# A two-layer hybrid block on one core: the second attention's query norm folded into tables and the exponential, spectral products cut in two, filter loads on GpSimd's queue, and a finer first step

## The chip, the core and the metric

The kernel runs on one core of a Trainium2 chip. The metric is the device time of one execution in microseconds; less is better. Over three executions the kernel before took 2256.63 us (median; 2256.52 to 2257.92). The engines are named as in the profile: PE is TensorE, DVE is VectorE, ACT is ScalarE, POOL is GpSimd, SP is SyncE, which here only issues DMAs.

## The reference

256 tokens of width 2048 go through two layers. The first has a sparse attention and a gated recurrence. The second has a long convolution with an implicit filter, taken through cosine and sine tables (a spectrum), and a dense grouped attention, both gated, then a feed-forward part. What matters for the change is this part of the second layer:

```python
q = rms_norm_2(q.reshape(B, S, N_Q_HEADS, HEAD_DIM), q_norm_g)
q = axial_rope(q, row, col)
s = jnp.einsum('bqkgd,bskd->bkgqs', qblk, k).astype(jnp.float32) * scale
p = jax.nn.softmax(s, axis=-1).astype(v.dtype)
...
uf = jnp.fft.rfft(u.astype(jnp.float32), n=2 * L, axis=1)
kf = jnp.fft.rfft(k, n=2 * L, axis=0)
return jnp.fft.irfft(uf * kf[None], n=2 * L, axis=1)[:, :L]
```

The norm of a query is one number for each token and head (the reciprocal root) times a gain for each of 128 places; the rotation mixes places of one head and leaves the first number a common factor.

## The kernel before

Nearly all the work is products of 256 tokens with weight matrices. Each float32 weight block is split into a rounded part `w_hi` (by ACT) and the rest `w_lo` (by DVE), and PE takes three matmuls for each product (hi by hi, lo by hi, hi by lo; L2089, L2090, L2091). The work is laid out in **steps**: one step is 256 rows of weights by 512 columns (128x1024 numbers in SBUF). In a plain step PE has four groups of these three matmuls. Eight steps are a chunk, 90 chunks are the program (steps 0 to 719). SP loads four slots `raw` of two steps each; ACT's `split_half` writes `w_hi` once the load is in and PE has finished the step three before; DVE's `split_half` follows ACT; PE waits for `split_lo` of its step. Everything else is hung between the steps by hand: constants such as `QN2_AT` or `ZS_AT` name the step (within its part of the program) at which an engine does a piece, and each engine's order is fixed by where that piece stands in its list. So a piece that DVE does in step k delays `w_lo` of step k+1, and PE waits if that is more than DVE's lead.

The places that the change touches:

- **The front.** SP loads x (`xt`, first half, two DMAs) and then the weights of the first step (`raw_first`). PE runs matmuls on a zeroed tile (`warm`, L2211) while it waits, turns the norm gains, then turns four blocks of x (`turn_h`, L2220) into PSUM. ACT and DVE keep these as `h_hi`, `h_lo` (L775, L1341, four each), and only then split the first step. PE starts when the whole first step is split.
- **Filter loads** (`filter_step` in ACT's list, `FW_AT` = step 183). ACT waits until DVE has cleared two tiles and issues four small DMAs, then later two for `f_w4`, two for `decay` and four tables.
- **The second attention's queries.** `QN2_AT` = 12 and 20, counted from step 256. DVE computes the reciprocal roots `rs` (`rstd`), scales four heads of one token block by root and gain (`scale_heads`, L1402, four instructions), and rotates them in the next step (`rotate2`, twelve instructions); then the same for the other token block. This is done for two groups of four heads.
- **Spectral products.** `ZS_AT` = [74, 78, 86, 90], also counted from step 256: at these steps PE multiplies z with the tables (L2642) after its own step, and three steps later DVE forms the product with the filter's spectrum (L1944 to L1949, six instructions in a row). `U_AT` = 35, 38, ..., 75, 78 are the steps after which PE turns blocks of u (L2618) for a short convolution; two steps later ACT (L1176) and DVE (L1920, L1925) handle them.

Of the kernel before, what the change touches and what calls it, by code (L numbers as in the profile page):

```python
# [22 lines left out]
P = 128  # L23
# [40 lines left out]
def hybrid_layers(nc, a, out):  # L64

    ctx = ExitStack()
    with ctx:
# [160 lines left out]
        ft = at("ft", [P, 2, W], F32, masks_at)  # L228
        ya_hi = at("ya_hi", [P, BKT, T], F32R, d0 + 80 * KB)
# [46 lines left out]
        raw_first = sem("raw_first")  # L276
        warm_ready = sem("warm_ready")
# [237 lines left out]
        ZS_AT = [74, 78, 86, 90]  # L515
# [39 lines left out]
        def _(sp):  # L555
# [24 lines left out]
            sp.dma_start(raw[:, 0, 0:2, :], tile_rows(w_in, 0, 2 * P, first_cols)).then_inc(raw_first, 16)  # L580
# [75 lines left out]
        def _(pool):  # L656
# [77 lines left out]

            pool.wait_ge(abs_added, 1)
# [4 lines left out]
        def _(act):  # L740
            act.dma_start(ident[:, :], a["c_ident"]).then_inc(first_in, 16)
            act.dma_start(stage_a[0:16, :], a["norm_g"].rearrange("o (k p) -> (o k) p", p=P)).then_inc(first_in, 16)
            act.dma_start(xm[:, :], a["meta_tokens"]).then_inc(meta_in, 16)
# [8 lines left out]
            def split_half(q, h, width=W, first=False):  # L752

                if first and h == 0:
                    act.wait_ge(raw_first, 16)
                elif h % 2 == 0 or (first and h == 1):
                    act.wait_ge(raw_in[h // 2], 16 * q + 16)
                if not (first and h < 4):
# [3 lines left out]
                               ACT.Copy).then_inc(split_hi, 1)  # L762

# [14 lines left out]
            for k in range(4):  # L778
                keep_h_hi(k)
# [262 lines left out]
            for n, (c0, width, m) in enumerate(CHUNKS):  # L1042
                for h in range(8):
                    split_half(n, h, width, first=(n == 0))
# [7 lines left out]
            def filter_step(g):  # L1052

                if g == FW_AT:
                    act.wait_ge(f_ready, 1)
                    for half in range(2):
                        lo, hi = HID * half, HID * half + HID
                        act.dma_start(f_w2[lo:hi, lo:hi], a["flt_w2_2"][0]).then_inc(fw_in, 16)
                        act.dma_start(f_w3[lo:hi, lo:hi], a["flt_w3_2"][0]).then_inc(fw_in, 16)
                for half in range(2):  # L1060

                    if g == FW_AT + 3 + 3 * half:
                        act.dma_start(f_w4[HID * half:HID * half + HID, :], a["flt_w4_2"][0]).then_inc(late_in, 16)
                    if g == FW_AT + 12 + 3 * half:
                        act.dma_start(decay[:, half, :], a["c_decay"][half * P:(half + 1) * P, :]).then_inc(late_in, 16)
# [53 lines left out]
            def attention2_step(g):  # L1119
# [35 lines left out]
                if r == 0 and 0 <= i < 8:  # L1155
                    act.wait_ge(logit_max, base_i + i + 1)
                    if i >= 2:
                        act.wait_ge(prob_turned, base_i + i - 1)
# [1683 lines left out]
```

## Time and profile before

| | |
|---|---|
| profiled execution, device time | 2255.29 us |
| its span in the trace | 2253.6 us |
| median of three unprofiled executions | 2256.63 us |
| PE busy | 2232.4 us, 99% of the span |
| DVE / ACT / POOL busy | 1338.2 / 1006.9 / 365.2 us |
| mean granted clock of PE | 0.998 |
| DMA | 398.97 MB, mean 177 GB/s |

The profiled execution took 1.7 us more than its span, and 1.34 us less than the median of the others. A busy PE is not PE at its peak, since matmuls are pipelined and their ends modelled; what is told surely is where PE stood idle and for whom, and where it ran at the lower of its two clock levels. In rows of the timeline the second number is the length of the row's stretch, and what stands in brackets at its end is the idle time of the engine before the row and what ended it.

### The profile page before, as it was taken

The page shows a single profiled execution, that of the slowest core. Times are in us where ns is not written, and L with a number is a line of the kernel's source. Part 1 is how long each engine was busy: PE and PEld are TensorE (multiplying, and loading weights), DVE is VectorE, ACT ScalarE, POOL GpSimd, SP SyncE. Part 2 cuts the span into 40 slices and gives each one's busy share as a digit, 9 for nine tenths or more (in the row PEclk, how much of TensorE's full clock was granted, in tenths as well). Part 3 has the DMA queues.
Part 4 walks back from the last instruction along what each step waited for, and adds up shares of the span by engine and source line. Part 5 has one row for each costly group of instructions (what it writes and reads, how often), then busy time and mean ns, then how long its engine had stood idle before and what let it go on. Part 6 is the DMA issues. An engine that isn't in the chain of part 4 may idle for free.

```text
span 2253.6 us, 27755 instructions
## 1 busy us (share of the span) xinstructions
PE 2232.4 (99%) x10652; PEld 1825.0 (81%) x10652; DVE 1338.2 (59%) x1727; ACT 1006.9 (45%) x1339; POOL 365.2 (16%) x457
## 2 busy tenths in 40 slices
PE   9999999999999999999999999999999999999999
PEld 7788889988878777788777888888888888888887
DVE  5878557968575565666565555555554455445454
ACT  6446544253444435555433344445444444444443
POOL 3878787830000000000000000000000000000000
PEclk9999999999999999999999999999999999999999
DMA  8555656444466634544535564555555555555553
GB/s 271 178 160 177 190 163 180 140 152 155 145 197 225 213 132 153 182 152 149 175 113 180 193 206 171 193 168 187 189 186 187 184 186 186 186 187 187 186 186 131
DMA packets 196224, 398.97 MB, mean 177 GB/s; under 512 B 9703, under 2 KB 35570, under 8 KB 190608
## 3 DMA queue, kind: packets, MB, share of 16 engines
q1 hardware_dynamic: 191216, 386.56, 51.8%
q0 software_dynamic: 2848, 7.66, 1.3%
q10 hardware_dynamic: 2064, 3.42, 0.5%
q8 instruction: 67, 1.10, 0.2%
q14 instruction: 29, 0.24, 0.0%
HBM read 395.51 MB, written 2.10 MB: 176 GB/s over the span
## 4 chain that ended last, share of the span: by engine, by line
PE 92%; DVE 5%; ACT 2%; issue 1%; ACTq 0%; DVEq 0%
PE ps L2089 26%; PE ps L2091 26%; PE ps L2090 26%; PE ps L2172 2%; PE ps L2173 2%; PE ps L2174 2%; DVE w_lo L1288 2%; PE ps L2358 1%; PE ps L2120 1%; PE ps L2656 1%; PE ps L2642 1%; PE ps L2514 1%; ACT sqj L869 1%; ACT w_hi L761 0%; PE ps L2702 0%
## 5 line engine op out<-in xcount | busy, mean ns | idle before, releaser
L1288 DVE TENSOR_TENSOR w_lo<-raw,w_hi 128x1024 fp32r<-128x1024 f32 x720 | 896.1, 1254 | 686.1 <-ACT w_hi L761 681.7
L761 ACT ACTIVATE w_hi<-raw 128x1024 fp32r<-128x1024 f32 x720 | 751.2, 1058 | 679.9 <-PE ps L2091 627.2
L2089 PE MATMUL ps<-w_hi,h_hi 128*128 128x512 f32 x1408 | 567.6, 403 | 4.7 <-DVE w_lo L1288 4.5
L2091 PE MATMUL ps<-w_hi,h_lo 128*128 128x512 f32 x1408 | 555.6, 395 | 0.0
L2090 PE MATMUL ps<-w_lo,h_hi 128*128 128x512 f32 x1408 | 553.2, 393 | 0.0
L2089 PEld LDWEIGHTS ps<-w_hi,h_hi 128*128 128x128 f32 x1408 | 265.2, 188 | 69.1 <-issue 6.7
L2091 PEld LDWEIGHTS ps<-w_hi,h_lo 128*128 128x128 f32 x1408 | 264.5, 188 | 61.8
L2090 PEld LDWEIGHTS ps<-w_lo,h_hi 128*128 128x128 f32 x1408 | 265.1, 188 | 58.4 <-issue 1.4
L2089 PE MATMUL ps<-w_hi,x1t 128*128 128x512 f32 x672 | 272.9, 406 | 5.2 <-DVE w_lo L1288 5.2
L2090 PE MATMUL ps<-w_lo,x1t 128*128 128x512 f32 x672 | 266.7, 397 | 0.0
L2091 PE MATMUL ps<-w_hi,x1t 128*128 128x512 f32 x672 | 265.5, 395 | 0.0
L2089 PEld LDWEIGHTS ps<-w_hi,x1t 128*128 128x128 f32 x672 | 126.7, 188 | 38.4 <-DVE w_lo L1288 6.8
L2091 PEld LDWEIGHTS ps<-w_hi,x1t 128*128 128x128 f32 x672 | 126.4, 188 | 30.6
L2090 PEld LDWEIGHTS ps<-w_lo,x1t 128*128 128x128 f32 x672 | 126.7, 189 | 29.0 <-issue 1.0
L2091 PE MATMUL ps<-w_hi,st_lo 128*128 128x512 f32 x352 | 140.4, 399 | 0.0
L2090 PE MATMUL ps<-w_lo,st_hi 128*128 128x512 f32 x352 | 138.7, 394 | 0.0
L2089 PE MATMUL ps<-w_hi,st_hi 128*128 128x512 f32 x352 | 138.1, 392 | 0.0
L2172 PE MATMUL ps<-h_hi,w_hi 128*128 128x272 f32 x384 | 112.8, 294 | 2.3 <-DVE w_lo L1288 2.3
L2173 PE MATMUL ps<-h_lo,w_hi 128*128 128x272 f32 x384 | 111.5, 290 | 0.0
L2174 PE MATMUL ps<-h_hi,w_lo 128*128 128x272 f32 x384 | 111.2, 290 | 0.0
L2090 PEld LDWEIGHTS ps<-w_lo,st_hi 128*128 128x128 f32 x352 | 66.1, 188 | 17.0
L2089 PEld LDWEIGHTS ps<-w_hi,st_hi 128*128 128x128 f32 x352 | 66.1, 188 | 15.9
(453 smaller groups left out, 2319.1 us busy)
## 6 DMA issues: line engine op xcount, KB each, us to landing
raw<-w_in SPq DMA_DIRECT2D x163, 1024.0 KB, 5.3
raw<-w_ffn_gate SPq DMA_DIRECT2D x44, 1024.0 KB, 5.2
raw<-w_ffn_up SPq DMA_DIRECT2D x44, 1024.0 KB, 5.1
raw<-w_ffn_down SPq DMA_DIRECT2D x44, 1024.0 KB, 4.8
raw<-w_out SPq DMA_DIRECT2D x32, 1024.0 KB, 5.1
raw<-w_branch SPq DMA_DIRECT2D x16, 1024.0 KB, 5.0
raw<-w_br_hyena SPq DMA_DIRECT2D x8, 1024.0 KB, 5.1
raw<-w_br_attn SPq DMA_DIRECT2D x8, 1024.0 KB, 5.0
```

Of the source, the lines that this page charges most:

```text
L761: act.activation(w_hi[:, h % 4, :, 0:width], raw[:, h // 2, 2 * (h % 2):2 * (h % 2) + 2, 0:width], ACT.Copy).then_inc(split_hi, 1)
L869: ins = act.activation(sqj[0:p, :], src, ACT.Square, accum_out=ms[0:p, col:col + 1])
L1288: dve.tensor_tensor(w_lo[:, h % 4, :, 0:width], raw[:, h // 2, 2 * (h % 2):2 * (h % 2) + 2, 0:width], w_hi[:, h % 4, :, 0:width].bitcast(F ...
L2089: pe.matmul(dst, hi, w_h, start=first, stop=False)
L2090: pe.matmul(dst, hi, w_l, start=False, stop=False)
L2091: return pe.matmul(dst, lo, w_h, start=False, stop=last)
L2120: ins = pe.transpose(ps[bank][:, x * T + b * P:x * T + (b + 1) * P], src[:, b, c:c + P], ident[:, :])
L2172: pe.matmul(dst, w_h, h_hi[:, k, :], start=(k == 0), stop=False)
L2173: pe.matmul(dst, w_h, h_lo[:, k, :], start=False, stop=False)
L2174: ins = pe.matmul(dst, w_l, h_hi[:, k, :], start=False, stop=(k == KT - 1))
L2358: ins = pe.matmul(ps[6 + c][0:rows, i * (P // 2):(i + 1) * (P // 2)].rearrange("p (k n) -> p k n", n=2 ** (lev - 1)), kl[:, i, c * P:c * P ...
L2514: ins = pe.matmul(ps[SPEC_BANK[i % 3]][:, :], left, right, start=(b == 0), stop=(b == NT - 1))
```

## The change

Four edits that do not depend on each other.

1. **Query norm.** `scale_heads` is gone for queries. The gain goes into rotation tables `rope_q2` (8 instructions of DVE once, at step 246). The root times 1/sqrt(128) goes into `rsq` (one instruction per group of heads) and is the scale of the exponential and of the maximum. Keys are treated as before.
2. **Spectral products.** The six instructions of DVE are cut three and three, the second half a step later; the first two products move one step back, `ZS_AT` = [75, 79, 86, 90].
3. **Filter loads.** All 12 DMAs move from ACT's queue to POOL's.
4. **Front.** The weights of the first step are loaded from ACT's queue ahead of `xm`, no longer from SP's. Their split is done in two halves of 128x512 after two of the four blocks of x instead of all four, and PE starts after the first half. One of four `warm` matmuls ahead of the turns and both behind them are gone.

```diff
+        rope_q2 = at("rope_q2", [P, NT, 2, 4, 32], F32, masks_at)
...
-        ZS_AT = [74, 78, 86, 90]
+        ZS_AT = [75, 79, 86, 90]
...
             load_x(0)
-            sp.dma_start(raw[:, 0, 0:2, :], tile_rows(w_in, 0, 2 * P, first_cols)).then_inc(raw_first, 16)
...
+            pool.wait_ge(f_ready, 1)
+            for half in range(2):
+                rows = slice(HID * half, HID * half + HID)
+                pool.dma_start(f_w2[rows, rows], a["flt_w2_2"][0]).then_inc(fw_in, 16)
+                pool.dma_start(f_w3[rows, rows], a["flt_w3_2"][0]).then_inc(fw_in, 16)
+            for half in range(2):
+                rows = slice(HID * half, HID * half + HID)
+                pool.dma_start(f_w4[rows, :], a["flt_w4_2"][0]).then_inc(late_in, 16)
+                pool.dma_start(decay[:, half, :], a["c_decay"][half * P:(half + 1) * P, :]).then_inc(late_in, 16)
+            pool.wait_ge(half_done, 8 * Q_OUT1)
...
+            def split_first():
+
+                act.wait_ge(raw_first, 16)
+                act.activation(w_hi[:, 0, 0, :], raw[:, 0, 0, :], ACT.Copy).then_inc(first_hi, 1)
+                act.activation(w_hi[:, 0, 1, :], raw[:, 0, 1, :], ACT.Copy).then_inc(split_hi, 1)
...
-            for k in range(4):
+            for k in range(2):
+                keep_h_hi(k)
+            split_first()
+            for k in range(2, 4):
                 keep_h_hi(k)
...
-                if g == FW_AT:
-                    act.wait_ge(f_ready, 1)
-                    for half in range(2):
-                        lo, hi = HID * half, HID * half + HID
-                        act.dma_start(f_w2[lo:hi, lo:hi], a["flt_w2_2"][0]).then_inc(fw_in, 16)
-                        act.dma_start(f_w3[lo:hi, lo:hi], a["flt_w3_2"][0]).then_inc(fw_in, 16)
...
-                                             bias=sm[:, 0, c:c + 1], scale=float(HD) ** -0.5,
+                                             bias=sm[:, 0, c:c + 1], scale=rsq[:, h // 4, b, h % 4 + x:h % 4 + x + 1],
...
+                if g == SPEC_AT + 3:
+                    for r in range(2):
+                        for j, (cs, gs) in enumerate(((0, 0), (1, 1), (0, 1), (1, 0))):
+                            part = g_q2[:, 64 * r + 32 * gs:64 * r + 32 * gs + 32]
+                            ins = dve.tensor_tensor(rope_q2[:, :, r, j, :], rope_2[:, :, cs, r, :],
+                                                    part.unsqueeze(1).broadcast_to([P, NT, 32]), ALU.mult)
...
-                        if g == QN2_AT[i] + 2 * b:
-                            if b == 0:
-                                dve.wait_ge(squared, (6 + i) * NT)
-                                rstd(P, 8, HD)
-                            scale_heads(x, P, 4, 4 * b, g_q2)
+                        if g == QN2_AT[i] and b == 0:
+                            dve.wait_ge(squared, (6 + i) * NT)
+                            rstd(P, 8, HD)
+                            dve.tensor_scalar(rsq[:, i, :, :], rs[:, 0:8].rearrange("p (b h) -> p b h", b=NT),
+                                              float(HD) ** -0.5, None, ALU.mult).then_inc(rsq_ready, 1)
+                            dve.wait_ge(rsq_ready, NT + i + 1)
                         if g == QN2_AT[i] + 2 * b + 1:
-                            rotate2(x, 4, b, (rot_ready, 2 * i + b + 1))
+                            rotate2_gained(x, 4, b, (rot_ready, 2 * i + b + 1))
...
                     if g == ZS_AT[i] + 3:
...
                         link(dve.tensor_tensor(spec[:, m, :], ft[:, 0, :], ft[:, 1, :], ALU.subtract))
+                    if g == ZS_AT[i] + 4:
                         dve.tensor_tensor(ft[:, 0, :], zc, ks, ALU.mult)
...
+                        if first_step:
+                            pe.wait_ge(h_lo_kept, e + 1)
+                            pe.wait_ge((first_lo, split_lo)[e], 1)
...
-            warm(4)
+            warm(3)
...
-            warm(2)
```

`rotate2_gained` issues the same twelve instructions as `rotate2`, with the tables of `rope_q2` (four of 32 columns for each half, token block b) in place of the cosines and sines.

DVE's order at the front, before. `h_lo` is what is kept of x, `w_lo` the rest of the weights; a 128x1024 row is a whole step:

```order
L1337 COPY vec_a<-ps 128x16
L1341 SCALAR_TENSOR_TENSOR h_lo<-ps,vec_a,h_hi 128x256 x4
L1288 TENSOR_TENSOR w_lo<-raw,w_hi 128x1024 x3
L1341 SCALAR_TENSOR_TENSOR h_lo<-ps,vec_a,h_hi 128x256 x2
L1288 TENSOR_TENSOR w_lo<-raw,w_hi 128x1024
```

And DVE's order at the same place of the changed kernel:

```order
L1346 COPY vec_a<-ps 128x16
L1350 SCALAR_TENSOR_TENSOR h_lo<-ps,vec_a,h_hi 128x256 x2
L1356 TENSOR_TENSOR w_lo<-raw,w_hi 128x512
L1359 TENSOR_TENSOR w_lo<-raw,w_hi 128x512
L1350 SCALAR_TENSOR_TENSOR h_lo<-ps,vec_a,h_hi 128x256 x2
L1297 TENSOR_TENSOR w_lo<-raw,w_hi 128x1024 x2
```

The first step's two halves moved ahead of two of the four kept blocks; ACT's order moved alike.

DVE's order in steps 276 to 280, the queries of the second group of heads, before (`uq` are the queries, `sq_170` a scratch tile; the rotation's first rows stand for all its twelve):

```order
L1305 TENSOR_TENSOR rs<-rs,nw 128x8
L1402 SCALAR_TENSOR_TENSOR uq<-uq,rs,g_q_63 128x128 x4
L1288 TENSOR_TENSOR w_lo<-raw,w_hi 128x1024
L1360 TENSOR_TENSOR sq_170<-uq,rope_68 128x128
...
L1288 TENSOR_TENSOR w_lo<-raw,w_hi 128x1024
L1402 SCALAR_TENSOR_TENSOR uq<-uq,rs,g_q_63 128x128 x4
L1288 TENSOR_TENSOR w_lo<-raw,w_hi 128x1024
```

And the same of the changed kernel:

```order
L1314 TENSOR_TENSOR rs<-rs,nw 128x8
L1924 TENSOR_SCALAR rsq<-rs 128x8
L1297 TENSOR_TENSOR w_lo<-raw,w_hi 128x1024
L1906 TENSOR_TENSOR sq_170<-uq,rope_q_179 128x128
...
L1297 TENSOR_TENSOR w_lo<-raw,w_hi 128x1024 x2
```

Where two groups of four scalings stood between splits, there is one small instruction, and the second pair of splits now has nothing between.

DVE's order in steps 333 to 338, the first spectral products (`ut` is the short convolution, `ft` and `spec` the products), before:

```order
L1920 SCALAR_TENSOR_TENSOR ut<-ps,vec_b,ut 128x255 x2
L1925 SCALAR_TENSOR_TENSOR ut<-ps,vec_b,ut 128x255 x2
L1944 TENSOR_TENSOR ft<-ps,filt 128x512
L1945 TENSOR_TENSOR ft<-ps,filt 128x512
L1946 TENSOR_TENSOR spec<-ft 128x512
L1947 TENSOR_TENSOR ft<-ps,filt 128x512
L1948 TENSOR_TENSOR ft<-ps,filt 128x512
L1949 TENSOR_TENSOR spec<-ft 128x512
L1288 TENSOR_TENSOR w_lo<-raw,w_hi 128x1024 x3
```

And the same of the changed kernel:

```order
L1970 SCALAR_TENSOR_TENSOR ut<-ps,vec_b,ut 128x255 x2
L1975 SCALAR_TENSOR_TENSOR ut<-ps,vec_b,ut 128x255 x2
L1297 TENSOR_TENSOR w_lo<-raw,w_hi 128x1024
L1994 TENSOR_TENSOR ft<-ps,filt 128x512
L1995 TENSOR_TENSOR ft<-ps,filt 128x512
L1996 TENSOR_TENSOR spec<-ft 128x512
L1297 TENSOR_TENSOR w_lo<-raw,w_hi 128x1024
L1998 TENSOR_TENSOR ft<-ps,filt 128x512
L1999 TENSOR_TENSOR ft<-ps,filt 128x512
L2000 TENSOR_TENSOR spec<-ft 128x512
L1297 TENSOR_TENSOR w_lo<-raw,w_hi 128x1024
```

A split now stands between the convolution and the products, and one between their halves. On PE the first spectral matmuls moved from behind step 330 to behind the turn of u that follows step 331.

## Rows read from the trace of the kernel before

**Rows 1.** The page's busy times: busy, share of the span, instructions.

```profile
PE 2232.4 (99%) x10652; PEld 1825.0 (81%) x10652; DVE 1338.2 (59%) x1727; ACT 1006.9 (45%) x1339; POOL 365.2 (16%) x457
```

**Rows 2.** PE's waits: for whom, us in total, times, longest.

```profile
PE ps L2089 <- DVE w_lo L1288: 10.7, 13, 2.4
```

**Rows 3.** Timeline of the front, 0 to 13 us.

```profile
1.60 6.36 PE L2211 MATMUL ps<-junk 128*128 128x512 f32 x8 [1.60 <-DVE junk L1332]
7.27 0.70 POOL L697 DMA_DIRECT2D stage_a<-mix_norm_g  x1 [6.68 <-DMA xt<-x]
8.38 1.09 PE L2220 MATMUL ps<-ident,xt 128*128 128x128 f32 x8 [0.27 <-DVE vec_a L1337]
8.86 1.57 ACT L775 ACTIVATE h_hi<-ps,vec_a 128x256 fp32r<-128x256 f32 x4 [5.29 <-PE ps L2220]
12.77 0.47 PE L2089 MATMUL ps<-w_hi,h_hi 128*128 128x512 f32 x1 [1.58 <-DVE w_lo L1288]
```

**Rows 4.** DMA issued at 1.79 us: queue, count, size, us to landing.

```profile
raw<-w_in SPq DMA_DIRECT2D x1, 512.0 KB, 7.9
```

**Rows 5.** Timeline around steps 4 and 8, 21 to 39 us.

```profile
21.32 1.06 ACT L761 ACTIVATE w_hi<-raw 128x1024 fp32r<-128x1024 f32 x1 [1.23 <-DMA raw<-w_in]
23.56 0.87 DVE L1341 SCALAR_TENSOR_TENSOR h_lo<-ps,vec_a,h_hi 128x256 fp32r<-128x256 f32 x2
25.63 0.48 PE L2089 MATMUL ps<-w_hi,h_hi 128*128 128x512 f32 x1
36.04 1.06 ACT L761 ACTIVATE w_hi<-raw 128x1024 fp32r<-128x1024 f32 x1
38.99 0.40 PE L2089 MATMUL ps<-w_hi,h_hi 128*128 128x512 f32 x1
```

**Rows 6.** Timeline around step 184, 640 to 660 us.

```profile
640.12 0.53 ACTq L1058 DMA_DIRECT2D f_w<-flt_w  x1
642.68 1.06 ACT L761 ACTIVATE w_hi<-raw 128x1024 fp32r<-128x1024 f32 x1 [5.21 <-issue]
645.15 0.47 PE L2089 MATMUL ps<-w_hi,y_hi 128*128 128x512 f32 x1 [0.90 <-DVE w_lo L1288]
659.23 0.39 PE L2481 MATMUL ps<-f_h,f_w 128*128 128x128 f32 x2
```

**Rows 7.** Timeline of steps 276 to 280, 933 to 947 us.

```profile
933.70 0.17 DVE L1305 TENSOR_TENSOR rs<-rs,nw 128x8 f32<-128x8 f32 x1
933.90 1.14 DVE L1402 SCALAR_TENSOR_TENSOR uq<-uq,rs,g_q 128x128 f32<-128x128 f32 x4
936.35 0.50 PE L2089 MATMUL ps<-w_hi,x1t 128*128 128x512 f32 x1 [1.04 <-DVE w_lo L1288]
940.41 0.50 PE L2089 MATMUL ps<-w_hi,x1t 128*128 128x512 f32 x1 [0.98 <-DVE w_lo L1288]
946.87 0.47 PE L2089 MATMUL ps<-w_hi,x1t 128*128 128x512 f32 x1 [0.59 <-DVE w_lo L1288]
```

**Rows 8.** Timeline of steps 330 to 334, 1115 to 1135 us.

```profile
1115.39 1.88 PE L2642 MATMUL ps<-zt,t_cos 128*128 128x512 f32 x4
1122.25 1.02 ACT L1176 ACTIVATE ut<-ps,vec_a,vec_b 128x256 f32<-128x256 f32 x2 [8.40 <-PE ps L2618]
1124.88 0.68 DVE L1944 TENSOR_TENSOR ft<-ps,filt 128x512 f32<-128x512 f32 x1
1130.24 0.79 PE L2089 MATMUL ps<-w_hi,x1t 128*128 128x512 f32 x1 [2.43 <-DVE w_lo L1288]
1134.56 0.60 PE L2618 MATMUL ps<-ident,u 128*128 128x128 f32 x4
```

**Rows 9.** Stretch 1130 to 1132 us: length, busy (count) per engine, granted clock, DMA.

```profile
1130.00:1132.00 2.00, 1.75 (x4) 1.47 (x5) 2.00 (x3) 0.00 (x0) 0.00 (x0) 0.50 0.00 0
```

**Rows 10.** Timeline around step 246, 828 to 836 us.

```profile
828.17 1.23 DVE L1288 TENSOR_TENSOR w_lo<-raw,w_hi 128x1024 fp32r<-128x1024 f32 x1 [4.88 <-ACT w_hi L761]
...
835.74 0.48 PE L2089 MATMUL ps<-w_hi,h_hi 128*128 128x512 f32 x1
```

More of the change, by code:

```diff
@@ L752, in split_half @@
             def split_half(q, h, width=W, first=False):
-                if first and h == 0:
-                    act.wait_ge(raw_first, 16)
-                elif h % 2 == 0 or (first and h == 1):
+                if h % 2 == 0 or (first and h == 1):
                     act.wait_ge(raw_in[h // 2], 16 * q + 16)
@@ L1342, in keep_h_lo, with split_first @@
                                          h_hi[:, k, META:TM].bitcast(F32), ALU.mult, ALU.subtract).then_inc(h_lo_kept, 1)
-            for k in range(4):
+            def split_first():
+                dve.wait_ge(first_hi, 1)
+                dve.tensor_tensor(w_lo[:, 0, 0, :], raw[:, 0, 0, :], w_hi[:, 0, 0, :].bitcast(F32),
+                                  ALU.subtract).then_inc(first_lo, 1)
+                dve.wait_ge(split_hi, 1)
+                dve.tensor_tensor(w_lo[:, 0, 1, :], raw[:, 0, 1, :], w_hi[:, 0, 1, :].bitcast(F32),
+                                  ALU.subtract).then_inc(split_lo, 1)
+            for k in range(2):
+                keep_h_lo(k)
+            split_first()
+            for k in range(2, 4):
                 keep_h_lo(k)
@@ L1867, in rotate2, with rotate2_gained @@
                            done if r else None)
+            def rotate2_gained(x, n_heads, b, done):
+                n_t = n_heads * 32
+                tmp = [sq2[:, j * n_t:(j + 1) * n_t].rearrange("p (g d) -> p g d", d=32) for j in range(4)]
+                for r in range(2):
+                    x1_, x2_ = x[:, :, 64 * r:64 * r + 32], x[:, :, 64 * r + 32:64 * r + 64]
+                    c1, s2, c2, s1 = (rope_q2[:, b, r, j, :].unsqueeze(1).broadcast_to([P, n_heads, 32]) for j in range(4))
+                    dve.tensor_tensor(tmp[0], x1_, c1, ALU.mult)
+                    dve.tensor_tensor(tmp[1], x2_, s2, ALU.mult)
+                    dve.tensor_tensor(tmp[2], x2_, c2, ALU.mult)
+                    link(dve.tensor_tensor(tmp[3], x1_, s1, ALU.mult))
+                    dve.tensor_tensor(x1_, tmp[0], tmp[1], ALU.subtract)
+                    ins = dve.tensor_tensor(x2_, tmp[2], tmp[3], ALU.add)
+                    if r == 0:
+                        link(ins)
+                ins.then_inc(done[0], 1)
+                dve.wait_ge(*done)
             def attention2_step(g):
```

41 lines of the change are left out of this document (23 added, 18 removed).

## The prediction

> **What bounds the kernel now.** I read the busy times first: PE works 99% of the span, the next engine 59% [rows 1]. So nothing is gained by less work on DVE or ACT as such; a saving has to come out of PE's idle time, or out of stretches where PE runs at the lower clock level. Then PE's waits: 13 of them, 10.7 us in all, are for DVE's `w_lo` [rows 2]. The timeline around each of these waits tells what held DVE up, and three of the four edits sit at one: the front, where PE has its first product at 12.77 after x was there at 7.27 at the latest [rows 3]; step 184 [rows 6]; steps 277 to 280 [rows 7]; step 334 [rows 8]. The other waits lie at steps that no edit reaches, so they stay. 0.2% of the time is 4.5 us, about what a measurement of this kernel can tell from no change.
>
> The sum is made against the profiled execution's 2255.29 us, which is 1.34 below the median of the runs shown; the forecast is then raised by 1.34.
>
> **Front.** The first `warm` matmuls fill PE to 7.96, 1.6 us for each of the four calls (8 rows of 0.8), and the turns of x start at 8.38 [rows 3]. With one call less PE is free at 6.4, so x sets the start; the gain vectors' DMA on POOL, which waits for the same x, went out at 7.27 [rows 3]. I take the turns to start at 7.7. From the turns to the first product 4.39 us pass (12.77 less 8.38): four blocks kept by ACT, a whole split by ACT, a whole split by DVE. In the new order: 0.48 to ACT's first block (8.86 less 8.38), two blocks at 0.36 to 0.4 each (1.57 for four), half a split of ACT (half of 1.06 [rows 5], with its fixed part about 0.6), half a split of DVE (half of 1.23 [rows 10], about 0.65): about 2.6 us. The first product is early by 4.39 - 2.6 + 0.7 = 2.5 us. This gain doesn't last. Step 4's split waits for its load until 21.32, `h_lo` behind it ends at 24.43, and PE begins at 25.63: 1.20 to spare [rows 5]. Step 8 is tighter: its split starts at 36.04, ACT's 1.06 and DVE's 1.23 with two gaps end at 38.4, PE begins at 38.99, 0.6 to spare [rows 5]. If that split is tied wholly to its load, 0.6 us of gain is left; if only step 4's is, 1.2. Value: -1.0. Worse end: the load of the first weights now shares the start with x. These 512 KB landed 7.9 us after 1.79, at 9.7 [rows 4]; if x came only with them, the turns would start at 9.7 and the first product at 12.3, a gain of 0.4. If x were held up by twice that delay (4.8 us after 7.27), the first product would come at 14.7, a loss of 1.9. Ends: -1.2 and +1.9.
>
> **Filter loads.** ACT issues from 640.12 on and then splits step 184 at 642.68, after 5.21 without work; PE waits 0.90 for it [rows 6]. With the issues on POOL, ACT splits as soon as load and buffer are there, the wait goes, and with it the slower first product behind a wait (0.47 to 0.50 where others have 0.39 [rows 6, 7]). Value: -1.0, ends -1.1 and 0 (the split is late for its buffer). What is queued behind POOL's new waits is only POOL's own list. The four small loads must be there for PE's matmul at 659.23 [rows 6]. Four issues at up to 0.70 from POOL [rows 3] from 640.1 end at 643, and even with the 7.9 of the first weights [rows 4] they land at 651: 8 us to spare. Cost 0.
>
> **Query norm.** The four scalings take 1.14 us in step 276 [rows 7], and DVE has no lead there. In their place stands one instruction of 128x8, 0.17 by the last of the norm's small ones [rows 7], 0.2 with its gap: 0.94 earlier at step 277, whose wait of 1.04 nearly goes. The wait of 0.98 at step 278 stays, since the twelve instructions of the rotation ahead of it are the same number at the same shapes. At step 280 DVE is 0.94 + 1.14 earlier, more than PE needs; PE gets there at 946.87 - 0.59 - 0.94 = 945.34, so 1.53 earlier in all, and the modelled ends and the slower first product add up to 0.3. Value: -1.7, ends -1.9 and -1.0 (if the second wait stays). The first pair (steps 268 to 272) has no wait and gives nothing. The table build, 8 instructions of fewer columns than a scaling of 0.28 (1.14 for four), comes to 2.3 at most at step 246; `w_lo` there is done at 829.40 and PE takes it at 835.74 [rows 10], so 6.3 us cover it; without the cover it would cost 2.3. A scale by a column instead of a constant, and three operands in the maximum: nothing; these instructions are in steps without a wait, ends 0 and +0.5.
>
> **Spectral products.** Before, PE has eight z matmuls from 1115.39 (two groups of 1.88, 3.4 at their pace) ahead of step 331 and of the turn of u behind it, so ACT's pass on u starts at 1122.25 after 8.40 of idleness, DVE's convolution behind it, and from 1124.88 six products of 0.68, 4.1 us, ahead of `w_lo` of step 334. PE waits 2.43 and then runs slowly: 1.4 by the working above [rows 8, 9]. Now the z matmuls stand behind the turn: the convolution is done about 3.4 earlier, at 1121.5; `w_lo` of step 334 follows by 1122.8, wanted at 1127.8 (1130.24 - 2.43); then three products (2.05) to about 1124.9, `w_lo` of step 335 to 1126.2, wanted at 1130.7; three products to 1128.3, the next `w_lo` to 1129.5, wanted at 1133.5. Each has 4 us to spare, so wait and slow spell both go: 2.43 + 1.4 + 0.1 for the first product. Value: -3.9, ends -4.2 and -2.5 (only the wait). What is late next: the second eight z matmuls. They now stand behind step 335, whose turn of u comes one step after that of 1134.56, less the 3.9: they end at about 1137.4 (1134.56 - 3.9 + 2.94 + 0.4 + 3.4). The first products, which they wait for, are done at 1128.3. PE wants the second products three steps later, at 1146. Until then DVE has twice 2.05, a split of 1.23 and a gate's two instructions (by the 0.68 of a product): 6.7, so 1144. 2 us to spare. Cost 0.
>
> **Sum.** 1.0 + 1.0 + 1.7 + 3.9 = 7.6; 2255.29 - 7.6 = 2247.7 profiled, 2249.0 for the median.
>
> **Rivals.**
> (a) The wait at step 334 goes, but the chip grants the lower level somewhere else, or other executions never had the spell at 1130. For it: one execution is all there is. Against: the drop follows the longest wait of all [rows 2]. Spectral gain 2.5: 2250.4.
> (b) x lands late. For it: both loads go out together. The Trainium skill ("DMA: Bandwidth & Descriptors", "Issuing engines are not separate DMA queues") says that DMAs from different engines share the same 16 engines and interleave, and only issue time is saved. The rows can bear that out: x is 1 MB, and half as much now starts beside it. By the row the front gains 0.4 (2249.6), at the far end it loses 1.9 (2251.9).
> (c) The products in two halves come late for the next z matmuls, or the splits between them meet steps with other pieces of DVE; cover 2 us, then PE waits 2 to 3: 2251.5.
> (d) The front's gain is lost altogether to loads: 2250.0.
> (e) The other side. The filter loads on POOL's queue land late, because POOL is held or its queue is behind with its large transfers. PE then stands at 659.23 [rows 6]. The cover is 8 us; each further us is one lost. Slower by over 0.2% (above 2261.1) needs 12.1 more than my forecast, so a landing after 671, over 27 us from the issue. Nothing in the rows is near that; POOL works 16% of the span [rows 1].
>
> **How the numbers follow.** The forecast with its small variants (sum within 1 us) 0.55, (a) 0.12, (b) with (d) 0.12, (c) 0.08, a gain over 9 us because other waits shrink along 0.08, (e) 0.03, anything else 0.02. The range goes from all better ends (1.2 + 1.1 + 1.9 + 4.2 = 8.4: 2248.2), with 1.7 for a median that moves and for gains unseen, 2246.5, to 2252.8, where two of the worse ones meet (2.5 for the spectral part, a front that loses 0.9 instead of gaining 1.0, or a new wait of 3.8). Faster means below 2252.1: the forecast, (a), most of (b) and (c), the better case: 0.86. Same: 0.11, from two worse ones together and from mixed cases of new waits. Slower: 0.03.
>
> **What the profile after would show.** Front: turns at about 7.7, first product at about 10.3, step 4's split still at about 21.3, step 8 early by 1 or less. Step 184: no wait, four issues on POOL's queue that land before 651. Steps 276 to 280: one wait of about 1.2 at step 278, none at 280. Step 334: no wait, no granted clock under 1 near 1130, first z matmuls behind the turn. PE's waits for `w_lo` sum to about 5 instead of 10.7. I am wrong if x lands after 9.7, if the spell of low clock turns up elsewhere at the same price, or if a wait that is not in the list stands behind one of the moved products.

## The result, and the profile after

The changed kernel took 2253.23 us (median of 20 executions, 2248.13 to 2256.4), the kernel before 2256.58 (20 executions, 2251.76 to 2261.05). The ratio is 0.9987 (95% interval 0.9981 to 0.9993): 3.3 us less by the medians, 2.9 by the ratio, where 7.6 were forecast. The gain is clear of the noise, but the time lies 0.4 above the range's upper end of 2252.8, and it isn't below the 2252.1 from which the prediction counts "faster". The profiled execution took 2251.38 us with a span of 2249.7, so 3.9 us less than the one before.

PE's waits of the changed kernel, from its view of waits (engine, tile, line, who was waited for; us in all, times, longest):

```profile
PE ps L2140 <- DVE w_lo L1356: 4.5, 1, 4.5
PE ps L2140 <- DVE w_lo L1297: 4.1, 8, 1.0
```

The 10.7 us of [rows 2] are 1.6 at the front and 9.1 in the body of the program; 4.1 are left in the body. But the front's wait has become one of 4.5 (L1356 is the first half of the first split), so the sum is 8.6 where about 5 was expected. The timeline of the front, and the DMAs issued at about 1.8 us (queue, size, us to landing):

```profile
1.59 4.34 PE L2267 MATMUL ps<-junk 128*128 128x512 f32 x6 [1.59 <-DVE junk L1341]
6.77 1.06 PE L2276 MATMUL ps<-ident,xt 128*128 128x128 f32 x8 [0.67 <-DMA xt<-x]
7.21 0.84 ACT L796 ACTIVATE h_hi<-ps,vec_a 128x256 fp32r<-128x256 f32 x2 [3.10 <-PE ps L2276]
10.84 0.63 ACT L782 ACTIVATE w_hi<-raw 128x512 fp32r<-128x512 f32 x1 [2.78 <-DMA raw<-w_in]
12.34 0.77 PE L2140 MATMUL ps<-w_hi,h_hi 128*128 128x512 f32 x1 [4.51 <-DVE w_lo L1356]
```

```profile
raw<-w_in ACTq DMA_DIRECT2D x1, 512.0 KB, 9.0
```

x came early, at 6.7, and the turns began 1.6 us sooner than in [rows 3]. Then everything waited for the first weights: from ACT's queue they landed 9.0 after 1.79, at 10.8, where SP's landed at 9.7 [rows 4]. PE stood idle for 4.51 us with no `warm` matmul in it. What that did to its clock is in the stretches (length; busy us and count of PE, PEld, DVE, ACT, POOL; granted clock; DMA share; GB/s):

```profile
10.00:12.00 2.00, 0.00 (x0) 0.00 (x0) 0.50 (x1) 1.16 (x3) 2.00 (x5) 0.87 1.00 251
12.00:14.00 2.00, 1.66 (x4) 1.40 (x5) 1.89 (x5) 1.66 (x3) 2.00 (x4) 0.50 1.07 381
14.00:16.00 2.00, 2.00 (x6) 1.52 (x6) 1.74 (x2) 1.06 (x1) 2.00 (x5) 0.50 1.05 354
16.00:18.00 2.00, 2.00 (x7) 1.51 (x6) 0.40 (x1) 0.00 (x0) 2.00 (x4) 0.50 1.04 319
18.00:20.00 2.00, 2.00 (x11) 1.71 (x10) 0.88 (x2) 1.74 (x3) 2.00 (x5) 0.92 1.07 340
```

The first product is 0.4 us earlier than before, and the first six us of products run at 0.50, which is 1.2 GHz. The turn of x behind step 0's work comes at 17.60 (15.64 before), the first product of step 1 at 18.30 (16.00 before): a lead of 0.4 has become a lag of 2.3, which is 2.7 lost. From step 17 on the lag is 1.9.

The other three edits did what was written. Step 184, steps 276 to 278 and steps 331 to 335:

```profile
641.78 1.06 ACT L776 ACTIVATE w_hi<-raw 128x1024 fp32r<-128x1024 f32 x1 [0.27 <-PE ps L2142]
643.46 0.56 POOL L740 DMA_DIRECT2D f_w<-flt_w  x1 [172.32 <-DVE f_w L1812]
...
935.81 0.17 DVE L1924 TENSOR_SCALAR rsq<-rs 128x8 f32<-128x8 f32 x1
936.01 1.22 DVE L1297 TENSOR_TENSOR w_lo<-raw,w_hi 128x1024 fp32r<-128x1024 f32 x1
941.35 0.50 PE L2140 MATMUL ps<-w_hi,x1t 128*128 128x512 f32 x1 [0.99 <-DVE w_lo L1297]
...
1118.94 1.02 ACT L1185 ACTIVATE ut<-ps,vec_a,vec_b 128x256 f32<-128x256 f32 x2 [4.97 <-PE ps L2673]
1121.57 1.22 DVE L1297 TENSOR_TENSOR w_lo<-raw,w_hi 128x1024 fp32r<-128x1024 f32 x1
1124.74 1.23 DVE L1297 TENSOR_TENSOR w_lo<-raw,w_hi 128x1024 fp32r<-128x1024 f32 x1
1127.93 1.23 DVE L1297 TENSOR_TENSOR w_lo<-raw,w_hi 128x1024 fp32r<-128x1024 f32 x1
```

Only the wait at step 278 is left in these places. I set the starts of PE's products of both traces side by side: between steps 183 and 185 the changed kernel gains 1.1 us, between 276 and 281 1.8, between 330 and 336 4.1 (the wait of 2.43 and the spell of [rows 9], which is gone). That is 7.0, where 6.6 stood in the sum. Against it are 1.9 of the front and 1.2 in steps 115 to 119: there both kernels wait twice for `kl` and then run at 0.50 from about 410 on, the one before until about 413, the changed one until nearly 418.

```profile
412.00:414.00 2.00, 2.00 (x10) 2.00 (x10) 1.93 (x3) 0.00 (x0) 1.78 (x3) 0.50 0.00 0
414.00:416.00 2.00, 2.00 (x11) 2.00 (x10) 1.97 (x3) 0.00 (x0) 1.84 (x3) 0.50 0.02 5
```

No edit touches these steps; the length of that spell differs between executions (3.4 or 6.8 us in the profiles of the kernels below, and absent in six of them). So one profiled execution carries terms of over 1 us that are not the kernel's.

### The profile page after: what moved, and what is told of

Read it like the earlier page. It is cut to its first block, busy times and chain, and to the rows that moved or that the text cites. A ratio compares the mean times of both kernels' runs of the same rounds, so it can differ in the third digit from the quotient of the medians.

```text
span 2249.7 us, 27743 instructions
## 1 busy us (share of the span) xinstructions
PE 2230.4 (99%) x10646; PEld 1826.2 (81%) x10646; DVE 1333.0 (59%) x1722; ACT 1009.5 (45%) x1340; POOL 370.9 (16%) x469
## 4 chain that ended last, share of the span: by engine, by line
PE 93%; DVE 4%; ACT 2%; issue 1%; DMA 0%; ACTq 0%; DVEq 0%
PE ps L2140 27%; PE ps L2142 27%; PE ps L2141 26%; PE ps L2228 2%; PE ps L2229 2%; PE ps L2230 2%; DVE w_lo L1297 1%; PE ps L2413 1%; PE ps L2171 1%; PE ps L2711 1%; PE ps L2697 1%; PE ps L2569 1%; ACT sqj L893 1%; PE ps L2757 0%; ACT w_hi L776 0%
```

## The experiments

Theory A: the front is a loss, because PE stands idle ahead of its first product and then gets the lower clock (A1), or because the first weights land late (A2). Theory P came up on the way, from a wait near 205 us that some kernels had and others not: GpSimd's filter features and DVE get in each other's way there. These are all the runs, of 4 to 12 executions each. They were measured in several groups, on three chips, each group with the kernel before beside it, and the ratio is that to the kernel before of the same group. So runs of different groups are compared by their ratios, and most of their intervals overlap:

| run | median us | before | ratio (95%) |
|---|---|---|---|
| e1 old front | 2249.25 | 2255.39 | 0.9970 (0.9958 to 0.9982) |
| e2 idle time filled | 2249.05 | 2255.39 | 0.9968 (0.9956 to 0.9980) |
| e3 first weights on SP | 2251.72 | 2255.39 | 0.9981 (0.9972 to 0.9990) |
| e4 both | 2247.33 | 2255.39 | 0.9964 (0.9951 to 0.9978) |
| e5 e1 without second `warm` | 2251.12 | 2256.02 | 0.9983 (0.9974 to 0.9992) |
| e6 e1, shift only | 2250.81 | 2256.02 | 0.9979 (0.9971 to 0.9988) |
| e7 e1, halves only | 2250.32 | 2256.02 | 0.9974 (0.9964 to 0.9984) |
| e8 e1, old query norm | 2252.15 | 2256.02 | 0.9986 (0.9975 to 0.9997) |
| e9 e4, features later | 2248.45 | 2256.90 | 0.9968 (0.9957 to 0.9980) |
| e10 e1, features later | 2252.07 | 2256.90 | 0.9980 (0.9971 to 0.9989) |
| e11 e9, rotation in halves | 2247.95 | 2256.90 | 0.9963 (0.9949 to 0.9977) |
| e12 e1, features onto the place | 2269.84 | 2256.90 | 1.0061 (1.0046 to 1.0077) |
| e13 e4, halves, fifth group held | 2245.49 | 2258.01 | 0.9944 (0.9929 to 0.9959) |
| e14 changed, fifth group held | 2250.25 | 2258.01 | 0.9967 (0.9955 to 0.9979) |
| e15 e2, fifth group held | 2247.55 | 2258.01 | 0.9956 (0.9942 to 0.9970) |
| e16 before, fifth group held | 2254.28 | 2256.97 | 0.9988 (0.9979 to 0.9997) |
| e17 e1, fifth group held | 2247.34 | 2256.97 | 0.9958 (0.9944 to 0.9972) |

**e1, the front of before.**

```diff
-            act.dma_start(raw[:, 0, 0:2, :], ...).then_inc(raw_first, 16)
+            sp.dma_start(raw[:, 0, 0:2, :], ...).then_inc(raw_first, 16)
...
-            warm(3)
+            warm(4)
...
+            warm(2)
```

and the first step split whole again, behind all four blocks of x.

> The changed kernel with the front of before (loads, order of the splits, both groups of warm matmuls); the other three edits stay. In the trace of the changed kernel the first product came at 12.34, then PE ran at a granted clock of 0.50 until about 18 us and stood 2.3 us behind the kernel before at step 1. Theory A (the front is a loss): this kernel is about 2 us faster than the changed one, near 2251 for a median of 2253.2, has its first product at about 12.8 at full clock, and is at step 19 at 79.0. Rival B (what was lost came by chance of that one execution): no more than 1 us between the two, step 19 at 79 to 81 in either.

0.9970 against the changed kernel's 0.9987: faster by 3.8 us, twice what theory A gave (the intervals just touch). The first product comes at 11.48, where 12.8 was expected, and at full clock:

```profile
11.48 0.50 PE L2116 MATMUL ps<-w_hi,h_hi 128*128 128x512 f32 x1 [1.50 <-DVE w_lo L1286]
```

**e2, PE's idle time filled.**

```diff
             for k in range(4):
                 turn_h(k)
+            warm(4)
```

> The changed kernel with four warm matmul calls behind the four turns of x, on PE only, to fill the 4.5 us in which PE stood idle there. Theory A1 (the loss is the clock, which fell because PE stood idle): first product at about 12.3 as before this edit, granted clock 1.00 from 12 to 18, step 1 begins at about 15.5, 2.7 earlier than in the changed kernel, and the whole is about 2 us faster. Rival A2 (the loss is the late load of the first weights, whatever PE does ahead): no change within 0.5 us at step 4.

```profile
7.59 3.60 PE L2267 MATMUL ps<-junk 128*128 128x512 f32 x8
12.30 0.47 PE L2140 MATMUL ps<-w_hi,h_hi 128*128 128x512 f32 x1 [1.11 <-DVE w_lo L1356]
```

```profile
12.00:14.00 2.00, 1.70 (x7) 1.43 (x8) 1.89 (x5) 1.63 (x3) 2.00 (x4) 1.00 1.06 381
```

A1 holds: the weights land as late and the first product comes at the same time as in the changed kernel (12.30, 12.34), but it runs at full clock, and step 1 begins 2.8 us sooner. By the ratios the kernel is 4.3 us faster than the changed one, where about 2 were expected.

**e3 and e4, the first weights back on SP, without and with three `warm` behind the turns.**

> The changed kernel with the weights of the first step loaded by SP behind x as before, no longer from ACT's queue; all else of the new front stays. Theory A2: they land at 9.7 where they landed at 10.81, the first product comes at about 11.2 to 11.5, 1 us earlier. Theory A1 says that PE then still stands idle for over 3 us between turns and first product, the granted clock still falls to 0.50, and step 4 is only about 1 us better than in the changed kernel, so no better than the kernel before.

> The changed kernel with both: the first weights on SP behind x, and three warm calls behind the turns. If both theories hold, first product at about 11.3 at full clock, 1.5 us ahead of the kernel before; at step 8 no more than about 0.6 to 1.0 of it is left, as its load has not moved. If the warm matmuls are in the way, the first product comes later than 11.5.

e3: the weights landed at 9.3 and the first product came at 10.85, 1.5 us earlier than in the changed kernel. But PE had stood idle for 2.19, less than the 3 expected, and the granted clock was 0.50 for 3.4 us all the same: of a lead of 1.9 over the kernel before 0.5 was left by step 1.

```profile
10.85 0.77 PE L2139 MATMUL ps<-w_hi,h_hi 128*128 128x512 f32 x1 [2.19 <-DVE w_lo L1355]
```

e4: first product at 11.0 at full clock. Then comes what the prediction read off [rows 5]: the load of step 4 is there at 21.58, PE waits, and of a lead of 1.8 us over the kernel before 0.9 is left at steps 4 and 8.

```profile
21.58 1.06 ACT L775 ACTIVATE w_hi<-raw 128x1024 fp32r<-128x1024 f32 x1 [3.28 <-DMA raw<-w_in]
24.74 0.50 PE L2139 MATMUL ps<-w_hi,h_hi 128*128 128x512 f32 x1 [0.66 <-DVE h_lo L1349]
```

But this is not a fixed cap. In the profiles of e9, e11 and e13, which have the front of e4, the same load is there at 20.5, PE doesn't wait at step 4, and 1.8 to 1.9 us of lead are left at steps 4 and 8. The row of e13:

```profile
20.52 1.06 ACT L778 ACTIVATE w_hi<-raw 128x1024 fp32r<-128x1024 f32 x1 [2.52 <-DMA raw<-w_in]
```

**e5, only the second `warm` taken from e1.**

> The kernel with the front of before and the other three edits, without the two warm calls behind the turns and nothing else. In the run with them the first product came at 11.48 and the granted clock stayed at 1.00. Theory A (idle time of PE lowers the clock): PE stands idle for about 3.2 us between the turns and the first product, the product comes at the same time, and then the granted clock is 0.50 for 3 us or more; 1.5 to 3 us lost by step 1. Rival B (two warm calls more or less change nothing; the new front lost by its load alone): step 4 within 0.3 us of the run with them, the median within 1 us of 2249.2.

```profile
12.33 0.50 PE L2116 MATMUL ps<-w_hi,h_hi 128*128 128x512 f32 x1 [3.21 <-DVE w_lo L1286]
```

```profile
12.00:14.00 2.00, 1.67 (x5) 1.34 (x6) 1.41 (x2) 0.31 (x1) 2.00 (x4) 0.77 1.07 384
14.00:16.00 2.00, 2.00 (x6) 1.61 (x5) 1.22 (x1) 0.75 (x1) 2.00 (x4) 0.50 1.04 364
```

Two calls fewer, an idle time of 3.21, and the clock falls: 1.5 us lost by step 1. A1 is shown without any change of loads. (That its first product is 0.85 later than e1's is the first group of `warm`: it took 6.00 us here and 5.15 in e1. The eight matmuls start 0.86 us apart at first and 0.43 apart later, and the change comes 1.7 us later here than in e1.)

**e6 and e7, the two parts of the spectral edit apart.**

```diff
-                    if g == ZS_AT[i] + 4:
+                    if g == ZS_AT[i] + 3:
```

(e6), and `ZS_AT = [74, 78, 86, 90]` (e7).

> The kernel with the front of before and the other three edits, its spectral products shifted one step (z matmuls at 75 and 79) but with all six instructions of DVE in one step again. Theory S1 (the shift does it: the convolution comes 3.4 us earlier, so that w_lo of step 334 goes ahead of the products): six products of 4.1 us from 1122.8 end at 1126.9 in the times of the kernel before, w_lo of step 335 at 1128.1, wanted at 1130.7: no wait, same time as with both. Rival S2 (the split in two does it): a wait for w_lo of 1 us or more remains near step 335.

> The kernel with the front of before and the other three edits, its spectral products in two halves but the z matmuls at 74 and 78 as before. Theory S1: the convolution ends at 1124.9 in the times of the kernel before, three products of 2.05 stand ahead of w_lo of step 334, which ends at 1128.2 instead of 1130.2, wanted at 1127.8: a wait of about 0.5 is left of 2.4, and no spell of low clock, so 0.5 us slower than with both. Rival: the halves don't help and a wait over 2 us stays.

Both as the expectations had it: with the shift alone no wait is left at steps 331 to 336 and nothing is lost there against e1, with the halves alone PE waits 0.38 and is 0.7 us later by step 336. The shift is the edit that pays; the halves add nothing to it. The medians of both are above e1's, with intervals that overlap; the profiles of both have a wait of 2.8 us near 207 that e1's doesn't have.

**e8, the query norm alone undone.**

> The kernel with the front of before and the other edits, its query norm of the second attention as before (four scalings for each token block, no tables, constant scale). If the norm's part is 1.7 to 1.8 us as read in the trace of the changed kernel (steps 277 and 280), this run is 1.8 us slower than the one with it in the profile between steps 276 and 281, with waits of 1.0, 1.0 and 0.6 there, and the difference at any other place is nil. Rival: part of it is made up by later waits, and less than 1 us is left at the end.

The three waits of [rows 7] are back (1.06, 0.98, 0.58), and 1.8 us are lost against e1 between steps 276 and 281. By the ratios e8 is 3.6 us slower than e1, twice as much, with intervals that overlap.

**e9, e10, e12: GpSimd's features moved.** GpSimd works through the filter features in 11 like groups in the first 450 us, at a pace of its own. The fifth begins at 201 or later in the profiles of the kernel before, the changed one, e1 and e8 and at 193 to 198 in those of e2 to e7 (the late and the early phase). In e2's profile DVE's small rotations and its split, and GpSimd's products of the fifth group beside them:

```profile
195.19 1.82 DVE L1297 TENSOR_TENSOR w_lo<-raw,w_hi 128x1024 fp32r<-128x1024 f32 x1
196.01 1.69 POOL L725 TENSOR_TENSOR part<-zf,w1g 128x384 f32<-128x384 f32 x1
196.93 0.85 DVE L1412 TENSOR_TENSOR sq<-ka,rope_k 128x64 f32<-128x64 f32 x1
197.84 1.03 DVE L1414 TENSOR_TENSOR sq<-ka,rope_k 128x64 f32<-128x64 f32 x1
200.96 1.79 DVE L1297 TENSOR_TENSOR w_lo<-raw,w_hi 128x1024 fp32r<-128x1024 f32 x1
202.81 0.63 PE L2140 MATMUL ps<-w_hi,h_hi 128*128 128x512 f32 x1 [2.35 <-DVE w_lo L1297]
```

The same instructions in the changed kernel's profile, where GpSimd waits for its load until 204:

```profile
198.69 1.22 DVE L1297 TENSOR_TENSOR w_lo<-raw,w_hi 128x1024 fp32r<-128x1024 f32 x1
199.83 0.22 DVE L1412 TENSOR_TENSOR sq<-ka,rope_k 128x64 f32<-128x64 f32 x1
204.13 0.82 POOL L725 TENSOR_TENSOR prod<-zf,w1g 128x384 f32<-128x384 f32 x1 [5.78 <-DMA zf<-c_features]
```

A rotation of 0.22 takes 0.85 or 1.03, so 0.63 or 0.81 more; a split of 1.22 takes 1.8; and a product of GpSimd that takes 0.82 alone takes 1.69. The Trainium skill (SBUF — State Buffer, "SBUF: two separate sides") says that DVE and GpSimd share a pair of ports as an exclusive lock, which a DVE instruction with two inputs in SBUF needs against a GpSimd instruction that reads SBUF, and that whoever has it holds it for the whole instruction while the other is blocked. By that rule a rotation waits for the rest of a GpSimd product of 0.82, and the 0.63 and 0.81 agree.

```diff
+            pool.wait_ge(half_done, 13)
             with pool.Fori(0, FEATS // 3) as g:
```

(e9 on e4, e10 on e1; e12 the same with 20 on e1.)

> In the traces so far GpSimd's fifth group of filter features (its 128x384 products) begins at 193 to 198 us in some kernels and at 201 or later in the others. In the first kind DVE's small rotations at 198 to 204 take 0.8 to 1.0 us instead of 0.2, w_lo takes 1.8 instead of 1.23, PE waits 2.4 to 2.8 at about 205 and in most of them the granted clock then falls to 0.50. This kernel is the one with the first weights on SP and three warm calls behind the turns, with GpSimd's loop of features held back until PE has done 13 steps. Theory P (DVE and GpSimd in each other's way at a tight place): fifth group at about 210, no wait over 0.5 at 203, no spell there, 2.5 to 4 us less in the profile at step 72 than the run without the wait, median 1 to 3 us less than its 2247.3. Rival: the wait at 205 has another cause (a load) and stays.

> The kernel with the front of before and the other three edits, with the same wait of GpSimd. Its profile had the fifth group at 201 and no wait there, but its six times ran from 2246.5 to 2252.2. Theory P: the long ones fell on the early phase, so the times come closer together and the median falls by 1 to 2 us from 2249.2. Rival: spread and median are unchanged.

> The kernel with the front of before and the other three edits, with GpSimd's loop held back to step 20, so that its fourth group begins at about 196 instead of the fifth at 201. Theory P: the collision comes on purpose: DVE's rotations at 198 to 204 take up to 1.0 us, PE waits 2.4 to 2.8 near 205, and the profile has lost 3 to 5 us at step 72 against the run without the wait (203.8). Rival: nothing there changes.

e12 makes the collision on purpose: fourth group at 193.93, PE waits 2.37 at 203.66 and 1.70 at the next step, 5 us lost against e1.

```profile
203.66 0.50 PE L2117 MATMUL ps<-w_hi,h_hi 128*128 128x512 f32 x1 [2.37 <-DVE w_lo L1287]
```

(The largest part of its 20 us is one wait of 11.6 at step 139: the features end later, at 497, and ACT's list stands behind them. So there is a limit to holding GpSimd back.) e9 and e10 are misses: in e9 the wait near 203 shrank from e4's 2.4 to 0.5, but in both there are new waits of up to 1.5 at steps 17 to 19 and of up to 1.8 at steps 29 and 30, on which groups now fall. Neither became faster: e9's ratio is 0.9968 after e4's 0.9964, e10's 0.9980 after e1's 0.9970, and e10's times lie no closer together than e1's (2248.9 to 2255.8, after 2246.5 to 2252.2). To move the whole loop only changes the place.

**e11, the rotation of the queries in two halves, on e9.**

```diff
-                        if g == QN2_AT[i] + 2 * b + 1:
-                            rotate2_gained(x, 4, b, (rot_ready, 2 * i + b + 1))
+                        for part in range(2):
+                            if g == QN2_AT[i] + 2 * b + 1 + part:
+                                rotate2_gained(x, 4, b, (rot_ready, 2 * i + b + 1), (part,))
```

> The first kernel of this call with the rotation of the queries cut into two halves of six instructions, the second one step later. The wait of 1.0 at step 278, which neither the changed kernel nor its variants had lost, is for w_lo behind twelve rotation instructions (2.9 us). With six ahead, w_lo of step 278 comes 1.4 us earlier: the wait of 1.0 goes, 1.1 us less by step 281 than the kernel without this edit. Rival: the second halves then stand ahead of the next w_lo and the wait moves to step 279 or 280.

The last wait of these steps is gone, and 1.3 us with it by step 281.

**e13 to e17, only the fifth group held.** The loop is cut in two, groups 0 to 3 and 4 to 10, with one wait between:

```diff
+                if g0:
+                    pool.wait_ge(half_done, 53)
```

> The changed kernel with one wait more: GpSimd begins its fifth group of filter features only when PE has done 53 steps. In the changed kernel's own profile that group began at 204 by itself, with no wait of PE near 205. If its executions often have the early phase (as those with other fronts did), part of its 3.9 us above the kernel with the old front comes from there and the median falls by 1 to 2 us from 2253.2; the front's loss (first product at 12.3, granted clock 0.50 behind it, step 4 at 27 to 28) stays. Rival: the phase plays no part in the changed kernel; median within 0.7 us of 2253.2.

> The changed kernel with four warm calls behind the turns (the run that had a wait of 2.35 at 202.8 and a spell of 0.50 behind it, fifth group at 193) with the same wait of GpSimd. Theory P: fifth group at 199 or later, no wait over 0.5 at 203, no spell there; 3 to 4 us less in the profile between 195 and 210 than without; median 1 to 3 us under 2249.05. Rival: the wait at 203 stays or comes back at another step of that stretch, as it did at steps 18 and 30 when the whole loop was held back.

> The version that the runs point to: the changed kernel with the first weights on SP, three warm calls behind the turns, the rotation of the queries in two halves, and the fifth group of features held to step 53. If all three add up, no wait over 0.5 at 203 and none at step 278, 1.1 us less than with the rotation whole, and a median of 2245 to 2246.5, where the best so far were 2247.3 and 2248.0. Rival: executions differ by other collisions of DVE and GpSimd, and the median stays at 2247 to 2248.

> The kernel before with the wait of GpSimd ahead of its fifth group of features and nothing else. If the phase is a lottery for the kernel before as well, its median falls by 2 us or more against the kernel before of the same call. If the kernel before, whose fifth group began at 203 in its profile, mostly has the late phase, it stays within 1 us, and the new front is what brought the early phase on.

> The front of before with the other three edits and the same wait of GpSimd. With the first kernel of this call it gives what the three edits are worth with the phase held in both: 6.6 us by the sum of the prediction (ratio to that kernel 0.9971), 7.0 by the traces (1.1 at step 184, 1.8 at steps 277 and 280, 4.1 at step 334). Against the changed kernel with the same wait (0.9967 of the kernel before) it gives the worth of the front alone: if that is still a loss, this kernel is at 0.9962 or lower.

In all five the fifth group began at 200 to 204 and PE had no wait over 0.4 near 205. e15 gains 4.6 us on e2 between 195 and 210 us, where e2's wait and low clock are gone. The changed kernel gained 0.0020 (0.9987 to 0.9967), some 4.5 us, more than expected. Its own profile had the late phase, and e14's profile shows no gain near 205, so that this gain comes from the phase is argued and not shown: it needs executions with the early phase among those that have a time only. The kernel before gained 2.7 us (0.9988), so it may pay for the phase as well. With the phase held everywhere:

- the three other edits: 0.9958 / 0.9988 = 0.9970, 6.8 us, beside 6.6 in the sum;
- the new front: 0.9967 / 0.9958, a loss of 2.0 us, with intervals that overlap (0.9955 to 0.9979 and 0.9944 to 0.9972);
- the new front with PE's idle time filled: 0.9956, level with the old.

That the front is a loss rests on more than these two ratios. In the profiles the first product of step 1 comes at 18.30 and 16.78 with the new front (changed kernel, e14), between 14.73 and 16.34 in the nine with the old one (mean 15.5; the kernel before, e1, e6, e7, e8, e10, e12, e16, e17), and at 15.53 and 14.89 with the new one filled (e2, e15). The mean loss is 2.0 us here too. The front of e4 has it at 13.90 to 14.22 (e4, e9, e11, e13); at step 8 it is some 1.1 us ahead of the mean of the old one, about what the prediction hoped for.

e13, which joins what paid, is the fastest: 0.9944, 12.5 us under the kernel before and some 9.7 under the changed one by the ratios. Its waits for `w_lo` in the body:

```profile
PE ps L2144 <- DVE w_lo L1299: 3.5, 7, 1.3
```

## Why the prediction was wrong

- **Front, -1.0 with ends -1.2 and +1.9: the step that failed.** It said that the turns of x start at 7.7 and the first product 2.6 us later, so at 10.3, and that "PE idles about 1.6 us between turns and first product, as long as the 1.58 before". The turns did start early (6.77). But the 2.6 us counted only ACT's and DVE's work and took the weights as there. They had landed at 9.7 from the third place of SP's queue [rows 4]; moved to ACT's queue they landed at 10.8. I asked what the shared start does to x (rival b, which didn't come true: x came at 6.7) and not what it does to the weights themselves, though even 9.7 plus half a split of each engine gives 11.0 and not 10.3, and e3, with 9.3, measured 10.85. Hence an idle time of 4.5, and with it a spell of low clock that cost 2.7 us. I had priced it at 1.4 and set it against a head start of 2.5, of which 0.4 was there. So the front lost 2.0 us where it was to gain 1.0. Rival (d), a front whose gain is lost altogether, comes nearest and has no loss; the worse end of +1.9 is near in size, but it stood for x held up, so that is luck. The sign "if the spell of low clock turns up elsewhere" came, at a higher price.
- **The cap at steps 4 and 8** never came to bear in the changed kernel. It was too firm: it held in e4 (0.9 kept of 1.8), but e9, e11 and e13 kept 1.8 to 1.9, as the load of step 4 was there at 20.5 and not at 21.3.
- **Filter loads, -1.0:** 1.1. The loads were issued from 643.46, where I had 640.1; the four small ones took 4.6 us to land, so they were there by 650, and no wait for them followed. (The 0.39 that I set beside the slower first products is in [rows 6] that of two smaller matmuls; the like of them is the 0.40 in [rows 5].)
- **Query norm, -1.7:** 1.8 in the trace and 1.8 by e8's. The wait at 278 stayed, as said.
- **Spectral products, -3.9:** 4.1; the times given for each split (1122.8, 1126.2, 1129.5) came out as 1122.8, 1126.0, 1129.2. Of its two parts the shift alone does it.
- **What was in none of the rivals:** the phase of GpSimd's groups. e14 and e16 put the hold at some 4.5 us for the changed kernel and 2.7 for the one before. If both are the phase, it took about 1.8 of the forecast gain; the difference is within the intervals.
- **The account.** -6.8 (three edits, e17 to e16) + 2.0 (front, e14 to e17) + 1.8 (what holding the group gives the changed kernel more than the one before) = -3.0, beside a measured 2.9 by the ratio. That this adds up proves nothing, as the three terms are made of the same ratios and cancel down to the measured one. What does count is that the traces, read without them, give 7.0 for the three edits and 2.0 for the front. So three terms of the sum hold and the fourth has the wrong sign: this is 3.0 of the 4.7 us that are missing. The rest is mainly the 1.8, whose cause is not shown.
- **The range.** The two worse ends that it names, 2.5 for the spectral part and a front that loses 0.9, give 2252.3 and not 2252.8. The chance of 0.11 for a change of less than 0.2% was given for two worse ends together; what came is one term that failed by itself, and the 1.8.

Open is why the new front should bring the early phase more often, if it does, and in how many executions: each execution but one has a time only. That the lengthened DVE instructions come from shared ports is the page's rule; the runs show only that they come and go with GpSimd's products.

## What to carry to other kernels

When loads that start a kernel are moved to another queue, work out when each of them lands, the moved one first, and start the chain from the latest; then ask what PE does until then, and keep it busy if that is longer than the 1.5 us that passed without harm here. A helper engine that runs through a long loop at its own pace can meet the tight places of another by chance: tie it to the program's steps at the one group that matters, not the whole loop. Shift a dependent piece of work by one step before cutting it in pieces.

## What the runs showed of the hardware

- A PE that stood idle for 4.5, 4.2, 3.2 and 2.2 us ahead of its first product (changed kernel, e14, e5, e3) had a granted clock of 0.50 for 6.8, 3.4, 3.4 and 3.4 us; with 1.6 or less it stayed at 1.00 there, in all the fifteen other profiles. The 3.4 us cost 1.4 to 1.6, the 6.8 us 2.7.
- Later in the program the idle time alone doesn't decide it. After 2.0 us of idleness at step 37 the granted clock stayed at 1.00 in the changed kernel and fell to 0.50 in e14; it fell there in e5, e12, e13, e16 and e17 too and costs 0.5 to 1.2 us by step 41, so e13's profile, the fastest kernel's, still has two such spells. After 2.41 at 205.70 in e4 it did not fall, after 2.35 at 202.81 in e2 it did. The stretch behind step 37, changed kernel and e14:

```profile
142.00:144.00 2.00, 1.65 (x13) 1.66 (x14) 1.93 (x8) 0.34 (x1) 1.76 (x4) 1.00 0.22 51
142.00:144.00 2.00, 2.00 (x11) 2.00 (x10) 1.96 (x4) 1.08 (x2) 1.77 (x3) 0.50 0.99 312
```

- Warm matmuls ahead of the turns take 5.15 (e1) to 6.76 us (e10) for the same eight instructions, so with the same front the first product comes up to 1.6 us apart in two executions (11.48 and 13.09).
- DVE instructions of 0.22 us took 0.85 to 1.03, and splits of 1.22 took 1.8, while GpSimd ran 128x384 products; a place without slack then costs 2.4 to 2.8 us of waiting. Between steps 40 and 60 the profiles with the early phase lost 2.9 us without a spell of low clock (e4) and 4.8 to 5.0 with one or with a second wait.
